# Pooling branch computed in the Q-projection stage in place of the attention stage

## The chip, the cores and the metric

One Trainium2 chip, all 8 cores, one launch, no traffic between cores. Each core computes 2048 rows (a quarter of one of the two sequences) from its own copy of the weights. The time is the device time of the slowest core in microseconds (us).

## What is computed

A decoder block with two gated branches over one normalised input. Cut to what matters:

```python
h = rms_norm(x, norm_gain)
pool_u, pool_z, q, k, v, attn_z, gate_logits = split(h @ w_in)
pooled = causal_multiscale_pool(pool_u)       # group g: trailing mean over 2, 4, 8, 16 rows, minus the row
pooled = einsum('bsgc,gcd->bsgd', pooled, pool_w) * pool_scale      # 4 groups of 128 channels
pool_branch = (pooled * silu(pool_z)) @ w_branch_pool
q, k = apply_rope(q), apply_rope(k)
o = sliding_window_gqa_with_sinks(q, k, v, sinks)    # window 128, 8 query heads on 2 key heads of 64
attn_branch = (o * silu(attn_z)) @ w_branch_attn
merged = sigmoid(gate0) * pool_branch + sigmoid(gate1) * attn_branch
out = rms_norm(x + merged @ w_out, final_gain)
```

D_MODEL is 1024, the sequence 8192, the batch 2; the pool, Q and gate widths are 512, 512 and 2 x 1024.

## The kernel before

A core works on four tiles s = 0 to 3 of 512 rows, each as four 128-row tiles t. All weights stay in SBUF as bf16; activations are kept transposed (channels on partitions), so that a "chunk" (`fm_chunk`, L339) is 8 accumulating matmuls of 128x128 weights by 512 rows into one PSUM bank. Each tile passes five stages, written as Python generators:

- `stage_a1` (norm): loads cos and sin and the x rows, RMS norm on ScalarE (Square, then scaled copy) and GpSimd, transposes on PE, gain on VectorE into hT; V per 128 rows; then the K chunk and its rotary step.
- `stage_a2` (Q): four Q chunks, each followed one chunk later by its rotary step (`rope_chunk`, L349): ScalarE copies the bank to SBUF (L352), PE multiplies by a rotation matrix (L356), VectorE multiplies by sin (L358) and cos (L361), GpSimd adds (L363). Two pairs of buffers take turns (`rope_ring`, L347): qkf with t2, and pA with pB, which the pooling uses too. At its end it does the first half of pooling for group 0.
- `stage_b` (attention): for each 128-row tile t and each of two key heads: scores on PE (L416), exponential on ScalarE (L420), mask on VectorE (L426), product with V on PE (L436); per t the SiLU of attn_z (`z_part`, a chunk on PE, tanh on ScalarE, one operation on VectorE), the division and gating on VectorE (L443 to L452; L448 multiplies the buffer sz), transposes on PE (L463). Pooling is spread through it: first half of group t+1 and second half of group t in tile t.
- `stage_m` (merge): for 8 output chunks oc: gate chunks g0 and g1, tanh on ScalarE, 4 + 4 matmuls for the two branches, VectorE (L640, L644), GpSimd add into mT (L648).
- `stage_o` (output): per 128 rows 16 matmuls (L675), residual on VectorE (L685), Square on ScalarE, final norm (L659), store. Two buffers `ro` take turns; x is loaded again into them.

Pooling of a group has two halves. `pool_a` (L471): a pu chunk on PE, a ScalarE copy to the buffer pu (L475), two small GpSimd copies of the 16 rows of history, g+1 shifted GpSimd adds (L482, L488); it returns the VectorE step `pool_a_fin` (L496, for tile 0 two small ones more), called later. `pool_b` (L508): a pz chunk, tanh (L511), VectorE (L513), a matmul by pool_w (L518) that reads the result of `pool_a_fin`, and VectorE (L520) into gpT, which merge reads. There is one buffer each for pu, pA, pB and spz, and two for pooled.

Every engine runs its instructions in the order in which the program emits them. `drive` (L695) sets that order: it takes one `yield` step of each of its generators in turn. The order by hand gives these stretches; their bounds are read off PE's timeline of the profiled execution:

| stretch | us | generators that take turns |
|---|---|---|
| S0 | 0 to 65.9 | a1(0), then a2(0); weights k, v, pu, q, z, pw, pz load |
| S1 | 65.9 to 154.6 | b(0) with a1(1); a2(1) joins in b(0)'s last part; the late weights load |
| S2 | 154.6 to 229.3 | b(1) with m(0); first norm steps of a1(2) |
| S3 | 229.3 to 274.9 | rest of a1(2), then a2(2), with o(0) |
| S4 | 274.9 to 349.2 | b(2) with m(1); first norm steps of a1(3) |
| S5 | 349.2 to 394.9 | rest of a1(3), then a2(3), with o(1) |
| S6 | 394.9 to 492.4 | b(3) with m(2) and then o(2), two steps of these to one of b |
| S7 | 492.4 to 571.3 | m(3), then o(3) |

`weights_late` (L282: w_bp, w_ba, gate columns, w_out) is emitted behind a2(0) on GpSimd's queue, ahead of S1. x, cos and sin are loaded on SP's queue in program order. A "tail" below is the part of a2 after the last output step, with no other stage taking turns.

Of the kernel before, what the change touches and what calls it, by code (L numbers as in the profile page):

```python
# [7 lines left out]
F32 = mybir.dt.float32  # L8
# [9 lines left out]
W = 512  # L18
# [3 lines left out]
C_K, C_V, C_PU, C_Q, C_Z, C_PZ, C_G0, C_G1 = 0, 128, 256, 768, 1280, 1792, 2304, 3328  # L22
# [79 lines left out]
def build_program(debug_taps=()):  # L102
# [30 lines left out]
    with es:  # L133
# [15 lines left out]
        qkf = sb("qkf", [128, W], F32)  # L149
# [39 lines left out]
        b_sz = [B("sz0")]  # L189
# [149 lines left out]
        def fm_chunk(c0, wkey, hi, n):  # L339
            bk = alloc1()  # L340
            for kc in range(8):
                op("pe", lambda e, kc=kc: e.matmul(bank(bk, n), lhsT=w_in[:, kc, c0:c0 + 128], rhs=hT[hi][:, kc, 0:n],  # L342
                                                   start=(kc == 0), stop=(kc == 7)),
                   reads=[b_w[wkey]] + b_hT[hi][0:max(1, n // 128)], writes=[b_bank[bk]])
            return bk

        rope_ring = [(qkf, t2, b_qkf, b_t2), (pA, pB, b_pA, b_pB)]  # L347

        def rope_chunk(bk, n, dst_ap, dst_bufs, tabs=None, slot=0):  # L349
            cs_, sn_, bcs_, bsn_ = tabs if tabs is not None else (cs, sn, b_cs, b_sn)  # L350
            qf, tf, bqf, btf = rope_ring[slot]
            op("act", lambda e: e.activation(out=qf[:, 0:n], in_=bank(bk, n), func=AF.Copy),  # L352
               reads=[b_bank[bk]], writes=[bqf])
            rel(bk)
            b2 = alloc1()
            op("pe", lambda e: e.matmul(bank(b2, n), lhsT=rm[:, :], rhs=qf[:, 0:n], start=True, stop=True),  # L356
               reads=[b_rm, bqf], writes=[b_bank[b2]])
            op("dve", lambda e: e.tensor_tensor(out=tf[:, 0:n], in0=bank(b2, n), in1=sn_[:, 0:n], op=ALU.mult),  # L358
               reads=[b_bank[b2], bsn_], writes=[btf])
            rel(b2)  # L360
            op("dve", lambda e: e.tensor_tensor(out=qf[:, 0:n], in0=qf[:, 0:n], in1=cs_[:, 0:n], op=ALU.mult),  # L361
               reads=[bqf, bcs_], writes=[bqf])
            op("pool", lambda e: e.tensor_tensor(out=dst_ap, in0=qf[:, 0:n], in1=tf[:, 0:n], op=ALU.add),  # L363
               reads=[bqf, btf], writes=dst_bufs)
# [13 lines left out]
        def z_part(hi, t, zi):  # L378
            bz = alloc1()
            for kc in range(8):  # L380
                op("pe", lambda e, kc=kc: e.matmul(bank(bz), lhsT=hT[hi][:, kc, t * 128:(t + 1) * 128],  # L381
                                                   rhs=w_in[:, kc, C_Z:C_Z + 512], start=(kc == 0), stop=(kc == 7)),
                   reads=[b_w["z"], b_hT[hi][t]], writes=[b_bank[bz]])
            op("act", lambda e: e.activation(out=sz[zi][:, :], in_=bank(bz), func=AF.Tanh, scale=0.5),
               reads=[b_bank[bz]], writes=[b_sz[zi]])
            op("dve", lambda e: e.scalar_tensor_tensor(out=sz[zi][:, :], in0=sz[zi][:, :], scalar=1.0,
                                                       in1=bank(bz), op0=ALU.add, op1=ALU.mult),
               reads=[b_sz[zi], b_bank[bz]], writes=[b_sz[zi]])
            rel(bz)
# [81 lines left out]
        def pool_a(s, g, hi):  # L471
            w = 2 << g
            pi = g % 2
            bk = fm_chunk(C_PU + g * 128, "pu", hi, W)
            op("act", lambda e: e.activation(out=pu[:, 16:16 + W], in_=bank(bk), func=AF.Copy),  # L475
               reads=[b_bank[bk]], writes=[b_pu])
            rel(bk)
            op("pool", lambda e: e.tensor_copy(out=pu[:, 0:16], in_=hist[:, g, :]), reads=[b_hist[g]], writes=[b_pu])
            op("pool", lambda e: e.tensor_copy(out=hist[:, g, :], in_=pu[:, W:W + 16]), reads=[b_pu], writes=[b_hist[g]])
            U = pu  # L480
            N = 16 + W
            op("pool", lambda e: e.tensor_tensor(out=pA[:, 1:N], in0=U[:, 1:N], in1=U[:, 0:N - 1], op=ALU.add),  # L482
               reads=[b_pu], writes=[b_pA])
            cur, curb, oth, othb = pA, b_pA, pB, b_pB
            sh, lo = 2, 1
            while sh < w:
                lo2 = lo + sh
                op("pool", lambda e, cur=cur, oth=oth, sh=sh, lo2=lo2: e.tensor_tensor(  # L488
                    out=oth[:, lo2:N], in0=cur[:, lo2:N], in1=cur[:, lo2 - sh:N - sh], op=ALU.add),
                   reads=[curb], writes=[othb])  # L490
                cur, curb, oth, othb = oth, othb, cur, curb
                sh, lo = sh * 2, lo2
            return lambda: pool_a_fin(s, g, pi, w, N, U, cur, curb, oth, othb)
# [65 lines left out]

        def stage_a2(s):  # L560
            hi = s % 2
            prev = None
            for c in range(4):
                nxt = (fm_chunk(C_Q + c * 128, "q", hi, W), qT[:, c, :], [b_qT[c]], (c + 1) % 2)
                if prev is not None:
                    rope_chunk(prev[0], W, prev[1], prev[2], slot=prev[3])
                prev = nxt
                yield
            rope_chunk(prev[0], W, prev[1], prev[2], slot=prev[3])
            yield  # L570
            pool_a(s, 0, hi)()
            yield

        def chain(*gs):
# [3 lines left out]

        def stage_b(s):
            hi = s % 2  # L580
            gt0 = 1 + 4 * s
            pend_fin = None
            z_part(hi, 0, 0)
            pool_b(0, hi, hi)
            yield
            for t in range(4):
                p0 = cnt["att"] % 2
                cnt["att"] += 2
                att_scores(s, t, 0, p0)
                if t > 0:  # L590
                    z_part(hi, t, 0)
                if pend_fin is not None:
                    att_finish_pe(*pend_fin)
                    pend_fin = None
                yield
                att_scores(s, t, 1, 1 - p0)
                if t > 0:
                    pool_b(t, hi, hi)
                yield ("qfree" if t == 3 else None)
                oa = alloc2()  # L600
                att_pv(s, t, 0, p0, oa)
                pfin = pool_a(s, t + 1, hi) if t < 3 else None
                yield
                att_pv(s, t, 1, 1 - p0, oa)
                gi = cnt["fin"] % 2
                cnt["fin"] += 1
                att_finish_dve(oa, 0, gi)
                if pfin is not None:
                    pfin()
                pend_fin = (hi, t, gi)  # L610
                yield
            att_finish_pe(*pend_fin)
            yield
# [222 lines left out]
```

How the kernel before makes its waits and increments, by code:

```python
        def replay(eng, name):  # L739
            for fn, wl, key, inc in S.streams[name]:
                for k, v in wl:
                    eng.wait_ge(sems[k], v)
                if fn is not None:
                    fn(eng).then_inc(sems[key], inc)
```

## Time and profile before

| | us |
|---|---|
| median of 2 runs | 577.04 (575.03 to 579.05) |
| profiled execution | 572.83 |
| span of its slowest core (core 5) | 571.3 |
| spans of all cores | 567.0 to 571.3 |
| PE busy, that core | 439.8 (77%) |
| VectorE, ScalarE, GpSimd busy | 231.2, 178.5, 164.0 (40%, 31%, 29%) |

Busy shares are means over stretches with different limits, so they are read by stretch. The rows further down are from core 5.

### The profile page before, as it was taken

The page shows a single profiled execution, that of the slowest core. Times are in us where ns is not written, and L with a number is a line of the kernel's source. Part 1 is how long each engine was busy: PE and PEld are TensorE (multiplying, and loading weights), DVE is VectorE, ACT ScalarE, POOL GpSimd, SP SyncE. Part 2 cuts the span into 40 slices and gives each one's busy share as a digit, 9 for nine tenths or more (in the row PEclk, how much of TensorE's full clock was granted, in tenths as well). Part 3 has the DMA queues.
Part 4 walks back from the last instruction along what each step waited for, and adds up shares of the span by engine and source line. Part 5 has one row for each costly group of instructions (what it writes and reads, how often), then busy time and mean ns, then how long its engine had stood idle before and what let it go on. Part 6 is the DMA issues. An engine that isn't in the chain of part 4 may idle for free.

```text
span 571.3 us, 7140 instructions; the slowest of 8 cores (567.0 to 571.3 us)
## 1 busy us (share of the span) xinstructions
PE 439.8 (77%) x2322; PEld 201.4 (35%) x2322; DVE 231.2 (40%) x330; ACT 178.5 (31%) x283; POOL 164.0 (29%) x223
## 2 busy tenths in 40 slices
PE   0129823788999989687999887788999967999860
PEld 0116312333434434343444344333444423444320
DVE  1111512364445562445464443455355335522232
ACT  2332234233237332421345324221343212222020
POOL 4111621033423431224234412134224321212111
PEclk9999955797999999999899999998999979899895
DMA  8994399990122200022304000232000001410032
GB/s 159 205 212 62 83 187 186 168 149 1 32 80 72 77 1 1 2 111 93 129 2 148 1 1 0 75 135 86 1 2 1 0 2 73 178 44 1 1 112 109
DMA packets 18773, 42.58 MB, mean 75 GB/s; under 512 B 1328, under 2 KB 7088, under 8 KB 18736
## 3 DMA queue, kind: packets, MB, share of 16 engines
q0 software_dynamic: 11824, 21.63, 19.2%
q1 hardware_dynamic: 6912, 20.49, 11.2%
q8 instruction: 19, 0.31, 0.2%
q14 instruction: 18, 0.15, 0.1%
HBM read 46.97 MB, written 8.39 MB: 97 GB/s over the span
## 4 chain that ended last, share of the span: by engine, by line
PE 61%; DMA 10%; DVE 9%; POOL 8%; issue 6%; ACT 5%; DVEq 0%; SPq 0%; POOLq 0%; ACTq 0%
PE ps L342 32%; PE ps L675 7%; DMA sb_xa<-x_c 7%; PE ps L632 4%; PE ps L637 4%; PE ps L381 3%; PE ps L356 3%; DVE sb_hT L330 3%; PE ps L416 2%; POOL sb_pB L488 2%; PE ps L370 2%; POOL sb_qT L363 1%; PE ps L436 1%; POOL sb_pA L482 1%; DMA sb_ro<-x_c 1%
## 5 line engine op out<-in xcount | busy, mean ns | idle before, releaser
L342 PE MATMUL ps<-sb_hT,sb_w_in 128*128 128x512 bf16 (+1 forms) x968 | 225.1, 382 | 5.9 <-DVE sb_sg L640 3.4
L342 PEld LDWEIGHTS ps<-sb_hT,sb_w_in 128*128 128x128 bf16 x968 | 92.7, 101 | 119.2 <-issue 26.6
L648 POOL TENSOR_TENSOR sb_mT<-sb_sg 128x512 bf16<-128x512 f32 x32 | 41.7, 1304 | 150.7 <-DVE sb_sg L644 118.5
L675 PE MATMUL ps<-sb_w_out,sb_mT 128*128 128x512 bf16 x256 | 63.9, 402 | 10.0 <-POOL sb_mT L648 6.9
L426 DVE TENSOR_TENSOR sb_PT<-sb_PT,sb_msk 128x1024 bf16<-128x1024 bf16 x32 | 23.6, 738 | 58.3 <-ACT sb_PT L420 58.3
L327 PE MATMUL ps<-sb_idb,sb_xs 128*128 128x128 bf16 x136 | 13.2, 255 | 42.9 <-ACT sb_xs L317 42.9
L640 DVE SCALAR_TENSOR_TENSOR sb_sg<-sb_sg,ps 128x512 f32<-128x512 f32 x32 | 21.9, 685 | 53.3 <-PE ps L632 53.3
L621 ACT ACTIVATE sb_sg<-ps 128x512 f32<-128x512 f32 x32 | 19.1, 596 | 77.2 <-POOL sb_mT L648 47.6
L675 PEld LDWEIGHTS ps<-sb_w_out,sb_mT 128*128 128x128 bf16 x256 | 25.4, 102 | 42.5 <-issue 19.0
L420 ACT ACTIVATE sb_PT<-ps 128x1024 bf16<-128x1024 f32 x32 | 32.7, 1021 | 24.3 <-PE ps L416 24.0
L303 POOL TENSOR_SCALAR sb_st<-sb_st 128x1 f32<-128x1 f32 x33 | 6.2, 188 | 116.4 <-ACT sb_sg L301 61.8
L301 ACT ACTIVATE sb_sg<-sb_ro 128x1024 bf16<-128x1024 f32 x16 | 16.9, 1056 | 70.7 <-DVE sb_ro L685 70.7
L330 DVE TENSOR_TENSOR sb_hT<-ps,sb_cst 128x1024 bf16<-128x1024 bf16 x17 | 20.8, 1222 | 37.2 <-PE ps L327 34.9
L370 PE MATMUL ps<-sb_w_in,sb_hT 128*128 128x128 bf16 x136 | 11.5, 240 | 31.2 <-DVE sb_hT L330 31.2
L659 DVE SCALAR_TENSOR_TENSOR sb_ro<-sb_ro,sb_st,sb_fg 128x1024 f32<-128x1024 f32 x16 | 20.5, 1284 | 33.2 <-POOL sb_st L306 33.2
L632 PE MATMUL ps<-sb_gpT,sb_w_bp 128*128 128x512 bf16 x128 | 32.9, 379 | 0.0
L637 PE MATMUL ps<-sb_goT,sb_w_ba 128*128 128x512 bf16 x128 | 32.8, 379 | 0.0
L381 PE MATMUL ps<-sb_w_in,sb_hT 128*128 128x512 bf16 x128 | 32.8, 402 | 0.0
L685 DVE SCALAR_TENSOR_TENSOR sb_ro<-ps,sb_ro 128x1024 f32<-128x1024 f32 x16 | 19.6, 1222 | 21.8 <-PE ps L675 13.9
L301 ACT ACTIVATE sb_xs<-sb_xa 128x1024 bf16<-128x1024 f32 x17 | 17.9, 1051 | 32.9 <-DMA sb_xa<-x_c 28.5
L626 ACT ACTIVATE sb_sg<-ps 128x512 f32<-128x512 f32 x32 | 19.1, 597 | 28.2 <-PE ps L342 21.0
L327 PEld LDWEIGHTS ps<-sb_idb,sb_xs 128*128 128x128 bf16 x136 | 10.7, 114 | 47.3 <-issue 45.1
(73 smaller groups left out, 478.4 us busy)
## 6 DMA issues: line engine op xcount, KB each, us to landing
sb_xa<-x_c SPq DMA_DIRECT2D x16, 512.0 KB, 7.2
sb_ro<-x_c SPq DMA_DIRECT2D x16, 512.0 KB, 3.6
out_c<-sb_ro POOLq DMA_DIRECT2D x16, 512.0 KB, 3.0
sb_w_in<-w_in_l POOLq DMA_DIRECT2D x4, 1024.0 KB, 36.2
sb_w_in<-w_in_l POOLq DMA_DIRECT2D x2, 2048.0 KB, 40.4
sb_w_out<-w_out_l POOLq DMA_DIRECT2D x1, 2048.0 KB, 57.9
sb_cs<-cosT SPq DMA_DIRECT2D x4, 256.0 KB, 2.8
sb_sn<-sinT SPq DMA_DIRECT2D x4, 256.0 KB, 3.2
```

The source lines that it names most:

```text
L301: op("act", lambda e: e.activation(out=junk_ap, in_=src_ap, func=AF.Square, accum_out=st[:, i:i + 1]), reads=src_bufs, writes=junk_bufs + ...
L327: op("pe", lambda e, kc=kc: e.transpose(out=tp[:, kc * 128:(kc + 1) * 128], in_=xs[xsi][:, kc * 128:(kc + 1) * 128], identity=idb[:, :]), ...
L330: op("dve", lambda e: e.tensor_tensor(out=hT[hi][:, :, t * 128:(t + 1) * 128], in0=tp.rearrange("p (k t) -> p k t", k=8), in1=gain_b, op=A ...
L342: op("pe", lambda e, kc=kc: e.matmul(bank(bk, n), lhsT=w_in[:, kc, c0:c0 + 128], rhs=hT[hi][:, kc, 0:n], start=(kc == 0), stop=(kc == 7)), ...
L370: op("pe", lambda e, kc=kc: e.matmul(bank(bv, 128), lhsT=hT[hi][:, kc, t * 128:(t + 1) * 128], rhs=w_in[:, kc, C_V:C_V + 128], start=(kc = ...
L381: op("pe", lambda e, kc=kc: e.matmul(bank(bz), lhsT=hT[hi][:, kc, t * 128:(t + 1) * 128], rhs=w_in[:, kc, C_Z:C_Z + 512], start=(kc == 0), ...
L420: op("act", lambda e: e.activation(out=PT[pti][:, :, :, :].rearrange("p a j q -> p (a j q)"), in_=S2, func=AF.Exp, scale=0.125), reads=[b_ ...
L426: op("dve", lambda e: e.tensor_tensor(out=PT[pti][:, :, :, :], in0=PT[pti][:, :, :, :], in1=mpair, op=ALU.mult), reads=[b_PT[pti], b_msk], ...
L632: op("pe", lambda e, kc=kc, bp=bp, oc=oc: e.matmul(bank(bp), lhsT=w_bp[:, kc, oc * 128:(oc + 1) * 128], rhs=gpT[hi][:, kc, :], start=(kc = ...
L637: op("pe", lambda e, kc=kc, ba=ba, oc=oc: e.matmul(bank(ba), lhsT=w_ba[:, kc, oc * 128:(oc + 1) * 128], rhs=goT[hi][:, kc, :], start=(kc = ...
L648: op("pool", lambda e, oc=oc: e.tensor_tensor(out=mT[:, oc, :], in0=sg0[:, :], in1=sg1[:, :], op=ALU.add), reads=[b_sg0, b_sg1], writes=[b ...
L675: op("pe", lambda e, kc=kc, half=half, yb=yb, t=t: e.matmul(bank(yb + half), lhsT=mT[:, kc, t * 128:(t + 1) * 128], rhs=w_out[:, kc, half ...
```

## The change

`stage_a2` takes over all pooling work of its tile: behind Q chunk c it does the second half of group c-2 (with the VectorE step of `pool_a_fin` first) and the first half of group c-1; groups 2 and 3 end behind the last Q chunk. `stage_b` keeps no pooling, and tile t = 0 handles its SiLU chunk behind its first scores like the others. Rotary steps no longer share pA and pB: the second pair is sz0 and an f32 view of PT0; for s = 1, whose Q stage begins while attention of tile 0 still uses those two, all steps use the first pair.

```diff
-        rope_ring = [(qkf, t2, b_qkf, b_t2), (pA, pB, b_pA, b_pB)]
+        pt0_f32 = PT[0][:, :, :, :].rearrange("p a j q -> p (a j q)").bitcast(F32)
+        rope_ring = [(qkf, t2, b_qkf, b_t2), (sz[0], pt0_f32, b_sz[0], b_PT[0])]
...
         def stage_a2(s):
             hi = s % 2
+            state = {"pfin": None}
+
+            def pa(g):
+                state["pfin"] = pool_a(s, g, hi)
+
+            def pb_(g):
+                state["pfin"]()
+                pool_b(g, hi, hi)
+
             prev = None
             for c in range(4):
-                nxt = (fm_chunk(C_Q + c * 128, "q", hi, W), qT[:, c, :], [b_qT[c]], (c + 1) % 2)
+                slot = (c + 1) % 2 if s != 1 else 0
+                nxt = (fm_chunk(C_Q + c * 128, "q", hi, W), qT[:, c, :], [b_qT[c]], slot)
                 if prev is not None:
                     rope_chunk(prev[0], W, prev[1], prev[2], slot=prev[3])
+                if c >= 2:
+                    pb_(c - 2)
+                if c >= 1:
+                    pa(c - 1)
                 prev = nxt
                 yield
             rope_chunk(prev[0], W, prev[1], prev[2], slot=prev[3])
+            pb_(2)
+            pa(3)
             yield
-            pool_a(s, 0, hi)()
+            pb_(3)
             yield
...
         def stage_b(s):
             hi = s % 2
-            gt0 = 1 + 4 * s
             pend_fin = None
-            z_part(hi, 0, 0)
-            pool_b(0, hi, hi)
-            yield
             for t in range(4):
                 p0 = cnt["att"] % 2
                 cnt["att"] += 2
                 att_scores(s, t, 0, p0)
-                if t > 0:
-                    z_part(hi, t, 0)
+                z_part(hi, t, 0)
                 if pend_fin is not None:
                     att_finish_pe(*pend_fin)
                     pend_fin = None
                 yield
                 att_scores(s, t, 1, 1 - p0)
-                if t > 0:
-                    pool_b(t, hi, hi)
                 yield ("qfree" if t == 3 else None)
                 oa = alloc2()
                 att_pv(s, t, 0, p0, oa)
-                pfin = pool_a(s, t + 1, hi) if t < 3 else None
                 yield
                 att_pv(s, t, 1, 1 - p0, oa)
                 gi = cnt["fin"] % 2
                 cnt["fin"] += 1
                 att_finish_dve(oa, 0, gi)
-                if pfin is not None:
-                    pfin()
                 pend_fin = (hi, t, gi)
                 yield
```

## Rows read from the trace of the kernel before

**Rows 1.** Cores: span from first to last instruction, mean granted TensorE clock.
```profile
core 5: 571.3 us, clock 0.935
```

**Rows 2.** Windows S1, S2, S3, S6: busy PE, PEld, DVE, ACT, POOL; clock, DMA.
```profile
65.90:154.60 88.70, 57.64 (x311) 26.29 (x310) 35.19 (x62) 29.71 (x45) 26.27 (x36) 0.79 0.71 125
154.60:229.30 74.70, 69.81 (x381) 30.72 (x380) 35.21 (x55) 30.51 (x46) 24.63 (x30) 1.00 0.16 50
229.30:274.90 45.60, 35.01 (x188) 16.71 (x187) 22.04 (x24) 12.83 (x23) 15.38 (x22) 0.96 0.19 71
...
394.90:492.40 97.50, 88.36 (x444) 37.69 (x443) 43.89 (x63) 29.22 (x45) 26.82 (x36) 0.95 0.07 28
```

**Rows 3.** Timeline of PE, end of S3: start, us, operation, [idle before, releaser].
```profile
264.78 1.10 PE L356 MATMUL ps<-sb_qkf,sb_rm 128*128 128x512 f32 x2 [1.60 <-ACT sb_qkf L352]
265.72 1.89 PE L342 MATMUL ps<-sb_hT,sb_w_in 128*128 128x512 bf16 x8
267.44 1.02 PE L356 MATMUL ps<-sb_pA,sb_rm 128*128 128x512 f32 x2
270.53 1.24 PE L356 MATMUL ps<-sb_qkf,sb_rm 128*128 128x512 f32 x2 [2.07 <-ACT sb_qkf L352]
271.56 3.48 PE L342 MATMUL ps<-sb_hT,sb_w_in 128*128 128x512 bf16 x8
274.88 1.89 PE L381 MATMUL ps<-sb_w_in,sb_hT 128*128 128x512 bf16 x8
...
278.35 0.38 PE L518 MATMUL ps<-sb_pooled,sb_pw 128*128 128x512 bf16 x1
278.57 1.67 PE L342 MATMUL ps<-sb_hT,sb_w_in 128*128 128x512 bf16 x7
```

**Rows 4.** Timeline, pooling chains of groups 2 and 3 in S2.
```profile
182.65 0.58 ACT L475 ACTIVATE sb_pu<-ps 128x512 f32<-128x512 f32 x1
187.41 0.69 DVE L496 SCALAR_TENSOR_TENSOR sb_pooled<-sb_pA,sb_pu 128x512 bf16<-128x512 f32 x1 [3.42 <-POOL sb_pA L488]
195.45 0.60 ACT L475 ACTIVATE sb_pu<-ps 128x512 f32<-128x512 f32 x1 [1.26 <-PE ps L342]
201.89 0.69 DVE L496 SCALAR_TENSOR_TENSOR sb_pooled<-sb_pB,sb_pu 128x512 bf16<-128x512 f32 x1 [1.63 <-POOL sb_pB L488]
```

**Rows 5.** Groups by line, ScalarE: xcount | busy, mean ns | idle before.
```profile
L475 ACT ACTIVATE sb_pu<-ps 128x512 f32<-128x512 f32 x16 | 9.5, 595 | 41.1 <-PE ps L342 30.5 <-PE ps L436 8.3 <-PE ps L327 2.2
```

**Rows 6.** Timeline, end of S0 and S1: loads, what waits for them.
```profile
66.89 12.26 SPq L248 DMA_DIRECT2D sb_xa<-x_c  x4
...
68.70 0.84 POOL L251 DMA_DIRECT2D sb_w_bp<-w_bp_l  x1
...
86.86 1.06 ACT L301 ACTIVATE sb_xs<-sb_xa 128x1024 bf16<-128x1024 f32 x1 [7.21 <-DMA sb_xa<-x_c]
...
103.74 1.22 DVE L330 TENSOR_TENSOR sb_hT<-ps,sb_cst 128x1024 bf16<-128x1024 bf16 x1
```

**Rows 7.** Timeline of PE in S2: its waits.
```profile
189.55 1.89 PE L342 MATMUL ps<-sb_hT,sb_w_in 128*128 128x512 bf16 x8 [1.18 <-ACT sb_PT L420]
...
203.33 1.89 PE L342 MATMUL ps<-sb_hT,sb_w_in 128*128 128x512 bf16 x8 [1.69 <-DVE sb_sg L640]
```

**Rows 8.** Windows: the 7 us after S6's longest wait.
```profile
463.30:470.30 7.00, 6.96 (x19) 2.17 (x20) 0.69 (x1) 1.02 (x1) 0.00 (x0) 0.57 0.01 2
```

**Rows 9.** Timeline of PE in S6: two waits.
```profile
463.34 3.57 PE L675 MATMUL ps<-sb_w_out,sb_mT 128*128 128x512 bf16 x8 [4.56 <-POOL sb_mT L648]
...
486.13 3.35 PE L675 MATMUL ps<-sb_w_out,sb_mT 128*128 128x512 bf16 x8 [3.05 <-DVE sb_ro L685]
```

**Rows 10.** Tile sb_xa, all 17 loads, from issue to landing.
```profile
DMA to landing us min/median/max: 3.3/7.0/13.1
```

**Rows 11.** Single lines: duration ns min/median/max, first and last start.
```profile
L448 DVE TENSOR_TENSOR sb_sz<-sb_sz,sb_rden x16: 692/1171/1806, 101.3 to 490.6; 128x512 f32<-128x512 f32 x16
...
L363 POOL TENSOR_TENSOR sb_qT<-sb_qkf,sb_t x8: 1260/1262/2176, 61.0 to 393.9; 128x512 bf16<-128x512 f32 x8
```

## Prediction

> **What bounds the kernel now.** I read the windows of the stretches first, then PE's timeline, then the timelines of the other engines around each place where PE waits. S0 to S7 are the stretches that the section on the kernel defines. In S2 PE is busy 69.8 of 74.7 us at full clock, while VectorE, ScalarE and GpSimd are each busy under half; S4 repeats this to 0.4 us [rows 2]. So attention beside merge is bound by PE. S3 (next tile's norm and Q stage beside output; S5 repeats it) has PE busy 35.0 of 45.6 [rows 2]. S1 is the loosest: 57.6 of 88.7 at clock 0.79, with the late weights on the DMA engines [rows 2]. The reader is to see that the pooling work now lies mostly in S2, S4 and S6, where PE has almost no gap, and that the change puts it behind S1, S3 and S5, after which attention starts.
>
> **What moves.** Per tile, stage B loses the PE work of four pz chunks, three pu chunks and four pool_w matmuls, and stage A2 gains it. A chunk of 8 matmuls takes 1.72 us from its start to the next instruction's (265.72 to 267.44), a pool_w matmul 0.22 (278.35 to 278.57), a rotary matmul 0.94 (264.78 to 265.72) [rows 3]. That is 7 x 1.73 + 4 x 0.22 = 13.0 us a tile, equal on both sides. No matmul is added or removed, so only waits can change the total, and PE's clock with them.
>
> **The new tail of the Q stage.** PE's order is now: q2, rotary 1, pz0, pool_w 0, pu1; q3, rotary 2, pz1, pool_w 1, pu2; rotary 3, pz2, pool_w 2, pu3; pz3, pool_w 3; then attention's first scores. pool_w g waits for VectorE's pooled g, at the end of a chain: ScalarE copy, GpSimd copies, g+1 adds, VectorE. That chain stands in S2: group 3 from 195.45 to 202.58, 7.1 us, and group 2 from 182.65 to 188.10, 5.45 us [rows 4]. It needs 0.3 us more of hand-over. What covers it now is another tile's merge chunks; these are gone in the tail.
> - pool_w 3: 7.1 + 0.3 less one pz chunk of 1.73 = 5.7 us of PE wait, in front of the whole attention stage.
> - Rotary 3 stands right behind pu2 on PE, but its ScalarE copy is queued behind the copy of pu2: two copies of 0.6 [rows 5] and 0.3 = 1.5.
> - pool_w 2: 5.45 + 0.3 less 1.5 + 0.94 + 1.73 = 1.6.
> - pool_w 0 and 1 have q, rotary and pz (4.4 us) as cover. Their chains are bounded below by 3.6 and 4.8, by dropping adds of about 1.2 from group 2's; in-order queues may hold them longer. I take 0.6 each, with 0 and 1.5 as bounds.
> - Rotary 1 keeps today's wait of about 1.6 behind the output stage's Square on ScalarE [rows 3].
>
> The sum is 11.6 us of waits. Today's tail has 1.60 + 2.07, and its last chunk at a low clock took 3.32 in place of 1.72 (271.56 to 274.88) [rows 3]: 5.3 in all. For the clock after the new waits I use S6: a wait of 4.56 was followed by 7.0 us at a mean granted clock of 0.57 [rows 8, 9], between the levels of 1.2 and 2.4 GHz, and (1 - 0.57) x 7.0 = 3.0 us were lost. Waits of 1.18 and 1.69 lost nothing [rows 7]. The wait of 5.7 is nearest to the 4.56, so 3.0. S3 and S5 thus pay 11.6 + 3.0 - 5.3 = **9.3 us each**, beside the 13.0 that another stretch gives back. Bounds: 4 (no clock loss, pool_w 0 to 2 covered) and 14.
>
> **S2 and S4 give back 13.0 and a little more.** The waits of 1.18 and 1.69 [rows 7] come while VectorE, in order, is held by pooled g waiting for GpSimd [rows 4]; that hold is gone. **-2.9 each**, bounds -4.9 (all of PE's idle there) and 0, if scores, exponential, mask and value product lack cover. I take -2.9, since a merge step of 1.73 still stands between all of these.
>
> **S6.** Its wait of 4.56 for the last mT add [rows 9] is partly the pooling chain ahead of that add on GpSimd; about 1 us of it goes. The output steps wait for their two buffers (3.05, [rows 9]) and lose one pz chunk of cover, which costs up to 1.9. I take **0** beyond the 13.0 given back, bounds -5 and +3.
>
> **S0 and S1.** S0 gains 13.0 of work and waits of 12.6 (the tail above without the output stage's, with two more VectorE operations per group in tile 0), and fills some 2 us of today's. It ends near 65.9 + 23.6 = 90. The moved steps issue no DMA, but the five late weight loads stand behind GpSimd's pooling adds: 68.70 becomes about 88 [rows 6]. On SP the next tile's loads wait for rotary 3 and go from 66.89 [rows 6] to about 78. So x tiles 0 and 1 are in before the weights start; ScalarE reaches them only behind the first exponential and SiLU tanh, about 4 us into S1. Tiles 2 and 3 need the buffers freed at about +8 and meet the weights: a load took 3.3 to 13.1 us [rows 10]; I take 10, as the third tile kept ScalarE waiting 7.2 us in this state [rows 6]. The last hT then stands about 26 us into S1. (Today it stands at 105, 39 into S1 [rows 6].) From there I estimate 16 us for the rest of attention at 6 us a 128-row tile (without merge chunks, the exponential and mask set its pace), then the Q stage: 12 chunks, 4 rotary and the small matmuls = 26, waits 10.5, clock 3. S1 ends at 90 + 26 + 16 + 39.5 = 171.5 against 154.6: +17, of which 13.0 is moved work. **Net +4**; bounds -6 and +14. S1's own PE work is the same (one tile's pooling leaves, another's comes).
>
> **Edits costed at nothing.** For tile 1 all rotary steps use one buffer pair; each waits for the add of the one before, 3 us after its matmul, while 6 us of PE work lie between. Without that cover it costs the 2.07 that such a wait takes now [rows 3], three times. The new pair for the other tiles (sz0 and the f32 view of PT0) is free by then. The late weights keep over 80 us from their issue to S2, which first reads them (88 to 171; now 68.70 to 154.60 [rows 2, 6]). The next tile's x is issued 20 us later but read over 20 us into S2 or S4, after loads of 7 us in the median [rows 10]. The last output row's DMA stands behind two pooling adds, and nobody waits for its buffer before the next output stage. Scores ahead of tile 0's z chunk: at most one softmax latency of about 2 us, hidden by z.
>
> **Sum.** +4 (S0, S1), -2.9 x 2 (S2, S4), +9.3 x 2 (S3, S5), 0 (S6, S7) = +17 us. The profiled execution took 572.8 us, 1.5 over its slowest core's span of 571.3 [rows 1], and lies 0.7% under the median of the runs, 577.0. So the forecast is 590 on the profile and **594 us** on the median, 3% slower.
>
> **Rivals.**
> 1. *The clock holds and the loads ease: no measurable change.* If PE keeps full clock across the 5.7 us waits, 3.0 goes at each of three tails, and if x tiles 2 and 3 come in 5 us in place of 10, 5 more: 577 + 17 - 14 = 580 us. For it: waits under 2 us cost no clock [rows 7]. Against: a 2.07 wait did [rows 3].
> 2. *Faster: pooling is what holds VectorE in attention.* Freed of it, S2, S4 and S6 lose all idle time (4.9 + 4.7 + 9.1 [rows 2]) and the 3.0 of clock: -22. That decides if the Q tail costs no more than today's gaps (pool_w 3's 5.7 against 5.3) and S1 is even: 577 - 21 = 556. Against it: the wait for pool_w 3 is fixed by in-order queues and by row durations, and S6's waits are mostly the output's own.
> 3. *More slower: VectorE and GpSimd collide.* GpSimd's rotary add has taken 2.18 us against 1.26, and VectorE's sz multiply 0.69 to 1.81 [rows 11], each beside work of the other. The tail packs both engines' work together. Two such meetings of 0.92 in the chains of each of four tails give +7, so 601.
> The Trainium skill's page SBUF — State Buffer (section "SBUF: two separate sides") makes rival 3 a rule: a VectorE operation with two SBUF inputs and a GpSimd operation that reads SBUF lock each other out for a whole instruction. By that rule the rotary and pooling steps, which the change puts side by side, would meet often, and this speaks against the change; the spread of the two lines agrees with it, but how often they meet in the new order no row shows.
> That the change doesn't do what it says is no case: the order is written by hand.
>
> **How the numbers follow.** A measurement of this kernel tells about 2% (11.5 us) from no change. Forecast 0.50 (0.44 slower, 0.06 within 2%, as its own spread of 586 to 604 crosses 588.6); rival 1 0.28, all within 2%; rival 3 0.14, slower; rival 2 0.08, faster. So 0.08 faster, 0.34 within 2%, 0.58 slower. The range of 576 to 608 takes in rivals 1 and 3 with their bounds and leaves out rival 2 and the far end of rival 3, about 0.15.
>
> **What would show it.** In the changed profile: PE waiting 5 to 6 us at L518's fourth matmul at the end of S0, S1, S3 and S5, then chunks at 3 us or more; S2 near 59 us (with attention's waits of 1 to 2 us gone) and S3 near 68; the late weights issued near 88 and S2 beginning near 171. The prediction is wrong if PE passes pool_w 3 in under 2 us, if S2 shrinks by over 18 us, or if S1 is done before 160.

## The result, and the profile after

The changed kernel takes **611.28 us** (median of 11 runs), the kernel before 574.99 us (10 runs): a ratio of 1.061, 95% interval 1.059 to 1.064. It is slower by 36 us where 17 were forecast: the sign was right, and the time lies 3 us past the range's upper end. The profiled execution has a slowest core of 608.4 us against 571.3 [rows 1]. In some executions of each kernel the cores of one die run at a lower clock and the time is longer (two of the changed kernel's 11, 619 and 672 us, and four of run 1's six); the ratios and the comparisons leave these out.

The windows of the changed kernel, by stretch, are from that core; columns as in [rows 2]: bounds, length, busy us (and instructions) of PE, PEld, VectorE, ScalarE, GpSimd, then granted clock, DMA share, GB/s. S1 is cut in three: up to the last hT, up to the first Q chunk, the Q stage.

```profile
core 1: 608.4 us, clock 0.922
...
53.00:98.30 45.30, 30.15 (x110) 11.79 (x110) 18.63 (x29) 6.84 (x12) 21.22 (x26) 0.90 0.13 36
98.30:130.70 32.40, 16.90 (x99) 8.94 (x99) 10.67 (x14) 13.99 (x21) 5.21 (x11) 0.61 1.01 167
130.70:151.20 20.50, 16.43 (x92) 6.89 (x93) 9.53 (x16) 7.28 (x11) 1.26 (x1) 0.75 1.08 169
151.20:189.80 38.60, 27.06 (x127) 11.18 (x124) 16.29 (x24) 8.31 (x14) 18.07 (x22) 0.98 0.21 57
189.80:251.00 61.20, 59.41 (x321) 25.59 (x321) 27.34 (x44) 25.56 (x38) 10.66 (x11) 0.95 0.11 35
251.00:319.30 68.30, 48.71 (x248) 22.36 (x246) 30.56 (x35) 17.50 (x31) 27.48 (x40) 0.97 0.19 70
...
449.00:531.40 82.40, 76.57 (x385) 32.55 (x385) 34.55 (x50) 25.15 (x38) 13.53 (x16) 0.92 0.07 22
```

| stretch | before | after | difference | forecast |
|---|---|---|---|---|
| S0 | 65.9 | 98.3 | +32.4 | +24.1 |
| S1 | 88.7 | 91.5 | +2.8 | -7.2 |
| S2 | 74.7 | 61.2 | -13.5 | -15.9 |
| S3 | 45.6 | 68.3 | +22.7 | +22.3 |
| S4 | 74.3 | 61.4 | -12.9 | -15.9 |
| S5 | 45.7 | 68.3 | +22.6 | +22.3 |
| S6 | 97.5 | 82.4 | -15.1 | -13.0 |
| S7 | 78.9 | 77.0 | -1.9 | 0 |

The forecast column is the prediction's terms with the 13.0 us of moved work put where it leaves and arrives. S2 to S7 came to +1.9 where -0.2 was forecast; **S0 and S1 came to +35.2 where 16.9 was forecast.** So 18 of the 20 us of error lie in these two. The forecast puts the low clock behind pool_w 3 into S3 and S5; in time it lies at the start of S2, S4 and S6.

PE's timeline at the end of S3, which answers to [rows 3]: start, us, operation, [idle before, releaser]. The changed kernel has these lines one further down (L519 is the matmul by pool_w, L357 the rotary matmul, L382 the SiLU chunk).

```profile
289.78 1.10 PE L357 MATMUL ps<-sb_qkf,sb_rm 128*128 128x512 f32 x2 [1.71 <-ACT sb_qkf L353]
...
293.02 0.38 PE L519 MATMUL ps<-sb_pooled,sb_pw 128*128 128x512 bf16 x1 [0.42 <-DVE sb_pooled L497]
...
300.12 0.38 PE L519 MATMUL ps<-sb_pooled,sb_pw 128*128 128x512 bf16 x1 [0.63 <-DVE sb_pooled L497]
...
303.77 1.10 PE L357 MATMUL ps<-sb_qkf,sb_rm 128*128 128x512 f32 x2 [1.55 <-ACT sb_qkf L353]
...
309.34 0.38 PE L519 MATMUL ps<-sb_pooled,sb_pw 128*128 128x512 bf16 x1 [2.75 <-DVE sb_pooled L497]
...
318.78 0.58 PE L519 MATMUL ps<-sb_pooled,sb_pw 128*128 128x512 bf16 x1 [5.61 <-DVE sb_pooled L497]
319.29 1.03 PE L417 MATMUL ps<-sb_qT,sb_kT 64*128 64x512 bf16 x2
320.25 3.60 PE L382 MATMUL ps<-sb_w_in,sb_hT 128*128 128x512 bf16 x8
323.64 2.64 PE L342 MATMUL ps<-sb_hT,sb_w_in 128*128 128x512 bf16 x8
```

The reader is to see the forecast tail: six waits of 12.67 us in all (forecast 11.6), the last of 5.61 (5.7) in front of the whole attention stage, and behind it a chunk of 3.60 us. The window behind that wait, which answers to [rows 8], has the clock at 0.57, between the levels of 1.2 and 2.4 GHz:

```profile
318.80:326.20 7.40, 7.40 (x19) 2.27 (x19) 2.44 (x4) 1.62 (x2) 0.00 (x0) 0.57 0.00 0
```

The same timeline for tile 0, at the end of S0:

```profile
66.85 0.38 PE L519 MATMUL ps<-sb_pooled,sb_pw 128*128 128x512 bf16 x1 [2.41 <-DVE sb_pooled L505]
...
75.43 0.38 PE L519 MATMUL ps<-sb_pooled,sb_pw 128*128 128x512 bf16 x1 [2.11 <-DVE sb_pooled L505]
75.64 3.27 PE L342 MATMUL ps<-sb_hT,sb_w_in 128*128 128x512 bf16 x8
80.46 1.10 PE L357 MATMUL ps<-sb_qkf,sb_rm 128*128 128x512 f32 x2 [1.55 <-ACT sb_qkf L353]
...
86.34 0.58 PE L519 MATMUL ps<-sb_pooled,sb_pw 128*128 128x512 bf16 x1 [3.05 <-DVE sb_pooled L505]
86.72 5.07 PE L342 MATMUL ps<-sb_hT,sb_w_in 128*128 128x512 bf16 x16
97.82 0.59 PE L519 MATMUL ps<-sb_pooled,sb_pw 128*128 128x512 bf16 x1 [6.04 <-DVE sb_pooled L505]
```

Here each wait for pool_w is longer than in S3 (15.2 us in five waits, with rotary 3 at 1.55 as there), and the clock falls inside the tail already: 3.27 us for 8 matmuls, 5.07 for 16, where full clock gives 1.73 and 3.45. The tail of before at this place has one wait:

```profile
63.23 1.10 PE L356 MATMUL ps<-sb_qkf,sb_rm 128*128 128x512 f32 x2 [1.30 <-ACT sb_qkf L352]
```

Two timelines of S0 say why the first waits are longer, VectorE's and GpSimd's:

```profile
64.39 1.58 POOL L364 TENSOR_TENSOR sb_qT<-sb_qkf,sb_t 128x512 bf16<-128x512 f32 x1 [1.55 <-DVE sb_qkf L362]
...
84.02 1.25 POOL L364 TENSOR_TENSOR sb_qT<-sb_qkf,sb_t 128x512 bf16<-128x512 f32 x1
```

```profile
64.77 1.23 DVE L502 TENSOR_TENSOR sb_pB<-sb_pA,sb_cst 128x16 f32<-128x16 f32 x1
...
84.16 1.67 DVE L497 SCALAR_TENSOR_TENSOR sb_pooled<-sb_pA,sb_pu 128x512 bf16<-128x512 f32 x1 [1.01 <-POOL sb_pA L489]
85.75 0.16 DVE L502 TENSOR_TENSOR sb_pB<-sb_pA,sb_cst 128x16 f32<-128x16 f32 x1
```

A small VectorE step of tile 0 (L502) takes 1.23 us in place of 0.16 and ends with GpSimd's rotary add; the pooled step takes 1.67 in place of 0.69 beside the next add and ends 0.56 behind it. The pooled step's durations over the whole execution (ns min/median/max) show that this second meeting comes in later tiles too, where pool_w 2 waits 2.75 (forecast 1.6):

```profile
L497 DVE SCALAR_TENSOR_TENSOR sb_pooled<-sb_pA,sb_pu x8: 683/1174/1666, 64.2 to 437.2; 128x512 bf16<-128x512 f32 x8
```

Last, ScalarE in S1, where the third x tile keeps it waiting as before [rows 6]:

```profile
116.48 1.06 ACT L301 ACTIVATE sb_xs<-sb_xa 128x1024 bf16<-128x1024 f32 x1 [7.55 <-DMA sb_xa<-x_c]
```

It starts 18 us into S1, and the last hT stands 32.4 us into S1, where 26 were forecast. Behind it attention runs alone; these are its SiLU chunks of two 128-row tiles and PE's waits between them:

```profile
137.84 1.90 PE L382 MATMUL ps<-sb_w_in,sb_hT 128*128 128x512 bf16 x8
141.49 0.38 PE L464 MATMUL ps<-sb_idb,sb_go 128*128 128x128 bf16 x4 [1.75 <-DVE sb_go L453]
...
144.47 0.60 PE L437 MATMUL ps<-sb_vA,sb_PT 128*128 128x65 bf16 x8 [1.71 <-DVE sb_PT L427]
...
145.96 3.60 PE L382 MATMUL ps<-sb_w_in,sb_hT 128*128 128x512 bf16 x8
```

### The profile page after: what moved, and what is told of

Its sections match the earlier page's. It is cut to its first block, busy times and chain, and to the rows that moved or that the text cites. A ratio compares the mean times of both kernels' runs of the same rounds, so it can differ in the third digit from the quotient of the medians.

```text
span 608.4 us, 7112 instructions; the slowest of 8 cores (602.9 to 608.4 us)
## 1 busy us (share of the span) xinstructions
PE 453.7 (75%) x2322; PEld 204.4 (34%) x2322; DVE 237.9 (39%) x330; ACT 177.6 (29%) x283; POOL 163.4 (27%) x223
## 3 DMA queue, kind: packets, MB, share of 16 engines
q0 software_dynamic: 11824, 21.63, 18.2%
## 4 chain that ended last, share of the span: by engine, by line
PE 62%; DVE 10%; POOL 7%; issue 7%; DMA 7%; ACT 5%; DVEq 0%; ACTq 0%; POOLq 0%; SPq 0%
PE ps L342 29%; PE ps L682 7%; PE ps L382 6%; DMA sb_xa<-x_c 5%; PE ps L644 4%; PE ps L639 4%; PE ps L417 3%; PE ps L357 3%; DVE sb_pooled L497 2%; POOL sb_pB L489 2%; DVE sb_hT L330 2%; PE ps L371 2%; POOL sb_pA L489 2%; DVE sb_ro L692 2%; POOL sb_pA L483 1%
## 5 line engine op out<-in xcount | busy, mean ns | idle before, releaser
L342 PEld LDWEIGHTS ps<-sb_hT,sb_w_in 128*128 128x128 bf16 x968 | 94.6, 102 | 113.9 <-issue 21.9
L327 PE MATMUL ps<-sb_idb,sb_xs 128*128 128x128 bf16 x136 | 14.5, 271 | 44.3 <-ACT sb_xs L317 44.3
L628 ACT ACTIVATE sb_sg<-ps 128x512 f32<-128x512 f32 x32 | 19.1, 596 | 79.6 <-POOL sb_mT L655 44.2
L382 PE MATMUL ps<-sb_w_in,sb_hT 128*128 128x512 bf16 x128 | 40.2, 471 | 0.0
L519 PE MATMUL ps<-sb_pooled,sb_pw 128*128 128x512 bf16 x16 | 7.1, 441 | 42.3 <-DVE sb_pooled L497 28.7
L301 ACT ACTIVATE sb_sg<-sb_ro 128x1024 bf16<-128x1024 f32 x16 | 16.9, 1056 | 61.8 <-DVE sb_ro L692 61.8
L666 DVE SCALAR_TENSOR_TENSOR sb_ro<-sb_ro,sb_st,sb_fg 128x1024 f32<-128x1024 f32 x16 | 20.5, 1283 | 33.2 <-POOL sb_st L306 30.6
L692 DVE SCALAR_TENSOR_TENSOR sb_ro<-ps,sb_ro 128x1024 f32<-128x1024 f32 x16 | 19.6, 1222 | 23.7 <-PE ps L682 15.1
L301 ACT ACTIVATE sb_xs<-sb_xa 128x1024 bf16<-128x1024 f32 x17 | 17.8, 1050 | 30.5 <-DMA sb_xa<-x_c 26.3
```

What stands on the lines that cost most here:

```text
L301: op("act", lambda e: e.activation(out=junk_ap, in_=src_ap, func=AF.Square, accum_out=st[:, i:i + 1]), reads=src_bufs, writes=junk_bufs + ...
L327: op("pe", lambda e, kc=kc: e.transpose(out=tp[:, kc * 128:(kc + 1) * 128], in_=xs[xsi][:, kc * 128:(kc + 1) * 128], identity=idb[:, :]), ...
L692: op("dve", lambda e, Y=Y, ri=ri: e.scalar_tensor_tensor(out=ro[ri][:, :], in0=Y, scalar=0.5, in1=ro[ri][:, :], op0=ALU.mult, op1=ALU.add) ...
```

## The experiments

Where nothing else is said, an edit is made to the changed kernel, and no work is added or left out. Ratios are to the kernel before, on the same chip. "First scores" of a tile is the start of its first score matmul on PE, as the median of the 8 cores; in the changed kernel these are 97.8, 189.5, 319.2 and 448.8, in the kernel before 71.4, 160.5, 280.4 and 402.4. In the kernel before a SiLU chunk and the second half of pooling group 0 stand between the start of the attention stage and its first scores (154.6 to 160.5 for tile 1); in the changed kernel nothing does. Rows are from the slowest core of the run.

**1 and 2. Which tiles pay?** Tile 0's pooling alone is moved (e1), or that of tiles 1 to 3 alone (e2); `stage_a2` and `stage_b` of before are kept beside the new ones.

```diff
+        def stage_a2(s):
+            return stage_a2_new(s) if s == 0 else stage_a2_old(s)      # e2: s != 0
+        def stage_b(s):
+            return stage_b_new(s) if s == 0 else stage_b_old(s)
```

> Only tile 0's pooling moves into its Q stage; tiles 1 to 3 keep it in attention. Theory (every exposed Q tail costs about 10 us, and tile 0's start adds a little): S0 ends 31 us later as in the changed kernel, and S1, relieved of tile 0's pooling, takes about 68 us against 88.7 before, so the total is about 586 us against 575. Rival (the start is the whole error: the late weights and x loads of S1 are displaced and S1 doesn't shrink by what it loses): 595 us or more.

> Only the pooling of tiles 1 to 3 moves; tile 0 is as in the kernel before. Theory (tails of about 10 us each, less some 5 us given back at the end): about 600 us against 575, and with the tile-0 kernel the two differences add up to the 36 of the whole change. Rival (the start is the whole error): about 591 us, and the last two attention stretches show nearly all of it.

Measured: 1.027 (1.023 to 1.031), +15.5 us (590.3 and 591.4, two executions), for e1 and 1.053 (1.046 to 1.060), +30.5, for e2: between the two expectations, and past both. In e1 tile 1's unmoved Q stage also has to do all rotary steps in one buffer pair, with no pooling between, and this shows in PE's timeline as waits of 1.93, 1.17 and 3.88:

```profile
161.09 1.53 PE L357 MATMUL ps<-sb_qkf,sb_rm 128*128 128x512 f32 x2 [1.93 <-ACT sb_qkf L353]
...
166.77 1.10 PE L357 MATMUL ps<-sb_qkf,sb_rm 128*128 128x512 f32 x2 [1.17 <-ACT sb_qkf L353]
...
171.75 1.95 PE L357 MATMUL ps<-sb_qkf,sb_rm 128*128 128x512 f32 x2 [3.88 <-ACT sb_qkf L353]
```

With these 7.0 us taken off, tile 0 alone costs about 8.5. That is an estimate: 1.2 of the 7.0 are a wait that the kernel before has there too, and the low clock behind the waits is not taken off. In e2 tile 1's first scores come 21.6 later (182.1 against 160.5) and the start of its attention stage 27.5 later (against 154.6), of which the changed S2 returns 13.5. So tile 1 costs about 14 and tile 0 about 8.5, which fits the +21.7 of S0 to S2 in the changed kernel, and the prediction had them at +1 together (+4, and -2.9 in S2). Tile 2 costs 9.8 (S3 and S4) and tile 3 5.6 (S5 to S7).

**3. Late weights ahead of tile 0's Q stage.**

```diff
-        drive([chain(stage_a1(0), stage_a2(0))])
+        drive([stage_a1(0)])
         weights_late()
+        drive([stage_a2(0)])
```

> The changed kernel with the five late weight loads emitted ahead of tile 0's Q stage, so that they are on the DMA engines while S0 computes and not while S1 loads x. Theory (S1 is slow from the order of ScalarE, from PE's low clock and from missing cover, and the loads cost 5 us at most): 606 to 609 us against 611. Rival (the weights collide with the x loads of S1 and that is what the forecast missed): 600 us or less, with the last hT 10 us earlier in S1.

Measured: 610.62 us, 1.061; no change. The weights are issued 40 us earlier (56.83) but are still loading at 117, and the third x tile is squared at 116.38, as in the changed kernel. The collision was not taken away, so this run tells nothing of it; run 7 asks again.

**4. The last pooling product behind attention's first scores.**

```diff
             pa(3)
+            last_pfin[s] = state["pfin"]
-            yield
-            pb_(3)
             yield
...
                 att_scores(s, t, 1, 1 - p0)
+                if t == 0:
+                    last_pfin[s]()
+                    pool_b(3, hi, hi)
```

> The changed kernel with the second half of group 3 (the step that waits 5.6 us at the end of each Q stage) put behind the first scores of attention, so that scores, the SiLU chunk and a merge chunk stand between pu3 and pool_w 3. Theory (the exposed wait and the low clock behind it are the cost): 4 x 4.5 us of wait and 3 x 3 us of clock go, about 585 us. Rival (the wait goes but only moves to the next late thing, the last rotary add or the exponential): 603 us or more, with a new wait ahead of the first scores.

Measured: 587.02 us, 1.020 (1.018 to 1.022): 24 us come back. PE's timeline at the same place:

```profile
301.81 0.60 PE L417 MATMUL ps<-sb_qT,sb_kT 64*128 64x512 bf16 x2
302.35 1.90 PE L382 MATMUL ps<-sb_w_in,sb_hT 128*128 128x512 bf16 x8
...
309.84 0.38 PE L519 MATMUL ps<-sb_pooled,sb_pw 128*128 128x512 bf16 x1 [1.50 <-DVE sb_pooled L497]
```

The wait falls from 5.61 to 1.50 and the SiLU chunk takes 1.90 us: the clock holds. First scores to first scores, S2 + S3 take 122.3 us (129.5 in the changed kernel, 120.2 before). In S1 the deferred product meets a new wait, of 12.08 us:

```profile
107.67 0.58 PE L519 MATMUL ps<-sb_pooled,sb_pw 128*128 128x512 bf16 x1 [12.08 <-DVE sb_pooled L505]
```

GpSimd has the late weights to issue between the pooling adds and the norm's small steps, ScalarE's scaled copies wait for these, the second exponential stands behind the copies, and VectorE's mask, which waits for the exponential, stands ahead of the pooled step.

**5. The rotary add on VectorE**, which removes the meetings of GpSimd's rotary add with VectorE.

```diff
-            op("pool", lambda e: e.tensor_tensor(out=dst_ap, in0=qf[:, 0:n], in1=tf[:, 0:n], op=ALU.add),
+            op("dve", lambda e: e.tensor_tensor(out=dst_ap, in0=qf[:, 0:n], in1=tf[:, 0:n], op=ALU.add),
```

> The changed kernel with the rotary adds on VectorE in place of GpSimd, so that no rotary add stands between two pooling chains or meets a pooled step. Theory (VectorE's pooled step and the rotary add on GpSimd hold each other up: 1.67 us in place of 0.69, and 1.23 in place of 0.17 for tile 0's small step): pool_w 2 waits 1.6 us in place of 2.75 in S1, S3 and S5, S0's waits shrink by about 3 in all, 603 to 606 us against 611. Rival (the meeting is off the path, or VectorE's extra 0.69 us takes its place): 610 to 613.

Measured: 611.94 us, 1.061 (1.057 to 1.064). S0 gains, with first scores of tile 0 at 94.2 in place of 97.8; but S2 + S3 take 131.1 in place of 129.5, and PE's waits at the end of S3 show why:

```profile
293.28 0.38 PE L519 MATMUL ps<-sb_pooled,sb_pw 128*128 128x512 bf16 x1 [1.22 <-DVE sb_pooled L497]
301.15 0.38 PE L519 MATMUL ps<-sb_pooled,sb_pw 128*128 128x512 bf16 x1 [1.32 <-DVE sb_pooled L497]
309.76 0.38 PE L519 MATMUL ps<-sb_pooled,sb_pw 128*128 128x512 bf16 x1 [2.13 <-DVE sb_pooled L497]
```

pool_w 2 gains 0.6, and pool_w 0 and 1 lose 0.8 and 0.7 to the add that now stands in front of the pooled step. So in S0 some 3 to 5 us come back (from tile 0's K rotary to its first scores 40.6 us, against 43.7 to 45.3 in the runs that leave this stretch as it is; medians of the cores). The edit also takes the add out of GpSimd's queue, so not all of this need be the meetings. In S3 and S5 their removal this way gains nothing, and 603 to 606 us were expected.

**6. PE kept busy through the wait**: 24 matmuls more (5.3 us), without effect on the output, ahead of pool_w 3.

```diff
             bm = alloc1()
+            for _ in range(24 if g == 3 else 0):
+                op("pe", lambda e: e.matmul(bank(bm), lhsT=pw[:, g, :], rhs=hT[hi][:, 0, :], start=True, stop=True),
+                   reads=[b_w["pw"]] + b_hT[hi], writes=[b_bank[bm]])
```

> The changed kernel with 24 more matmuls (into the bank that pool_w 3 then overwrites) ahead of pool_w 3, 5.2 us at full clock, so that PE is busy while it waits for the pooled group. The wait's length stays as it is. Theory (the clock falls because PE idles, and that costs 3.0 us behind each of three waits and some 2 in S1's start): 600 to 603 us against 611, with the first merge chunk of S2, S4 and S6 at 1.73. Rival (the slow stretch behind the wait has another cause): 611 or more.

Measured: 601.73 us, 1.045 (1.040 to 1.049). The wait's time is now filled, and the chunks behind it run at full clock (window of 8 us from there):

```profile
312.00:320.00 8.00, 7.68 (x42) 3.03 (x40) 4.05 (x6) 3.42 (x5) 0.00 (x0) 1.00 0.00 0
```

First scores to first scores, S2 + S3 and S4 + S5 are 3.1 and 3.2 us shorter (126.4 each): the low clock behind the tails of tiles 1 and 2 costs about 3 each, as forecast. It is not so for the other two. S1, which starts behind tile 0's wait, is 4.0 shorter (87.6 in place of 91.6) where "some 2" were expected: ScalarE's first Square starts 3.0 us into S1 in place of 5.1, and the last hT stands 2.2 us earlier. S6 and S7 give nothing back (137.8 and 137.9 from tile 3's first scores to the last PE instruction).

**7 and 8. The late weights behind the fourth x load of S1**, in the changed kernel (e7) and in the kernel before (e8).

```diff
                     norm_cp(*pn)
+                if s == 1 and t == 1:
+                    weights_late()
...
-        weights_late()
         drive([stage_b(0), stage_a1(1)], on_qfree=stage_a2(1))
```

> The changed kernel with the late weight loads emitted behind the fourth x load of S1, so that x has the DMA engines alone. Sending them ahead of tile 0's Q stage told nothing, as they were still loading when S1's x came. Theory (the loads cost what the third tile's wait of 7.5 us shows, less a lone load of about 4): x tiles 2 and 3 come 5 us earlier and S1 is 4 to 6 us shorter, 605 to 607 us against 611. Rival (S1 is set by ScalarE's order and PE's clock alone): 610 to 612.

> The kernel before with the same one step: late weights behind the fourth x load of S1. Theory (the collision is the longest wait of S1 in the kernel before too): the last hT at 95 us in place of 105, 565 to 569 us against 575. Rival (the weights now come late for the first merge chunks): 575 or more, with a new wait for them early in S2.

Measured: e7 606.69 us, 1.052 (1.048 to 1.056), e8 570.21, 0.989 (0.985 to 0.992). In e7 the last hT comes 29.3 us into S1 in place of 32.4, and S1 takes 89.2 in place of 91.6. So the collision of weights and x costs 3.1 us up to the last hT and 2.4 of S1, where 4 to 6 were expected; but the kernel before pays it too, and e8 gains about as much as e7 (its last hT comes at 101.3 in place of 105, where 95 was expected). It does not explain the difference between the two kernels.

**9. Runs 4 and 7 together.**

> Both steps on the changed kernel: group 3's second half behind the first scores, and the late weights behind the fourth x load of S1. Theory (two causes in different places, so they add): 611 - 24 - 5 = 582 us, the 12 us wait for pool_w 3 of tile 0 in S1 shorter as the weight issues no longer stand on GpSimd's queue. Rival (both were paid by the same wait in S1): 586 to 588 us, as with the deferral alone.

Measured: 582.89 us, 1.010 (1.007 to 1.013): the two gains add. Against run 8, which has the same order of loads, the first scores of tile 0 come 17.2 us later (88.6 against 71.4), S1 is as long (84.6 and 84.9), S2 to S5 are 1.5 longer together, and from tile 3's first scores to the last PE instruction 7.5 come back, since 7.4 us of the moved PE work now stand ahead of the first scores. So with both edits nearly all that is left of the loss, 17.2 - 7.5 = 9.7 us, lies in S0's tail.

**10. S1 with PE kept busy**: e7 with 14 matmuls more ahead of each norm transpose of tile 1 and 6 ahead of V, gating transposes and late value products.

> The changed kernel with the late weights behind x (606.7 us before this step), and with further matmuls in S1 at the places where PE waits: 14 ahead of each group of transposes, 6 ahead of each V part, of each output transpose and, from the third 128-row tile on, of the second value product. Theory (S1 is longer than forecast as PE, with no pooling chunks between, runs it at a granted clock of 0.6 to 0.75): clock near 1 in S1 and 599 to 602 us. Rival (S1 waits on ScalarE and VectorE, and PE's clock costs nothing there): 606 us or more, the added matmuls only in the way.

Measured: 611.56 us, 1.060 (1.057 to 1.063), 5 us slower than e7. Windows up to the last hT, up to the first Q chunk, and the Q stage:

```profile
96.50:130.00 33.50, 28.48 (x167) 12.86 (x168) 11.18 (x17) 14.31 (x21) 8.06 (x14) 0.90 0.44 81
130.00:150.00 20.00, 18.33 (x122) 8.27 (x119) 10.67 (x17) 6.92 (x10) 1.27 (x1) 1.00 1.04 159
```

The clock rises from 0.61 to 0.90 and from 0.75 to 1.00, and yet S1 takes 92.1 us, first scores to first scores (e7 89.2). Of the 5 us, 3 lie in S1; the rest lies in S0 and from tile 3 on, where nothing was edited. The run does not settle what the clock costs in S1: the added matmuls stand ahead of the transposes, and the last hT comes 33.4 us into S1 where run 7 has 29.2 (medians of the cores), so a gain of some us can hide behind them.

**11. Waits filled in the kernel before**: e8 with 6 and 8 matmuls more ahead of rotary 1 and rotary 3 of tiles 2 and 3, and 19 ahead of the first output matmul of S6, to hold the clock through the waits of [rows 3, 9].

```diff
             b2 = alloc1()
+            warm(b2, h, nw)       # nw = 6 or 8 for tiles 2 and 3
...
                 yb = alloc2()
+                if s == 2 and t == 0:
+                    warm(yb, 1, 19)
```

> The kernel before with the late weights behind x (570.2 us, 1.1% under the kernel before), and with further matmuls at its waits: 6 and 8 ahead of two rotary matmuls at the end of the Q stages of tiles 2 and 3, 19 ahead of the first output matmul of S6. Theory (waits of 1.6, 2.07 and 4.56 us cost a low clock behind them on top): 1.6 us in S3 and in S5 and 3.0 in S6 come back, 563 to 566 us. Rival (the clock falls anyway, or the time lost there is made up later): 569 to 571.

Measured: 566.6 us, 0.982 (0.978 to 0.985). The last chunk of S3 takes 1.89 us where run 8 has 3.35 behind its wait of 2.08:

```profile
271.95 1.89 PE L347 MATMUL ps<-sb_hT,sb_w_in 128*128 128x512 bf16 x8
```

Against run 8, S4 + S5 are 1.8 shorter and the time from tile 3's first scores on 3.1, which is about what was expected; S2 + S3 are not shorter (120.2 and 120.3). The intervals of the two ratios touch, so the gain over run 8 rests on these rows more than on the times.

**12. Norm of tile 1 ahead of tile 0's attention**, on top of e7.

```diff
+        a1_1 = stage_a1(1)
+        next(a1_1)
-        drive([stage_b(0), stage_a1(1)], on_qfree=stage_a2(1))
+        drive([stage_b(0), a1_1], on_qfree=stage_a2(1))
```

> The changed kernel with the late weights issued behind the fourth x load of S1 (606.7 us in its own run), and with one more edit: the first norm step of tile 1 (loads of cos, sin and two x tiles, two Squares, two scaled copies) is emitted ahead of tile 0's attention, where PE stands about 6 us before its last pooling product, in place of behind the first scores, exponential and SiLU tanh. No work is added or left out. Theory: S1 did not shrink as forecast because ScalarE's order starts the norm chain 4 us or more into S1 and everything behind it (transposes, V, K) waits for that chain; then PE's wait of 3.25 us for the first scaled copy goes, the third and fourth x load start some 7 us earlier, the last hT stands about 23 us into S1 in place of 29, and the time falls to 600 to 602 us. Rival: attention's own chain of scores, exponential, mask and value product with chunks at low clock sets S1's pace; then hT comes earlier but the first scores of tile 1 do not, and the time stays at 605 to 608 us.

Measured: 603.95 us, 1.051 (1.047 to 1.055), between the two expectations. ScalarE's third Square starts 5.3 us into S1 (99.3) in place of 18.2, with no wait for its load:

```profile
104.60 1.06 ACT L301 ACTIVATE sb_xs<-sb_xa 128x1024 bf16<-128x1024 f32 x1
```

The same three windows of S1 in this kernel:

```profile
99.30:120.50 21.20, 12.11 (x85) 7.49 (x85) 9.20 (x12) 9.13 (x14) 5.89 (x10) 0.58 0.53 109
120.50:143.40 22.90, 17.92 (x107) 7.51 (x108) 10.30 (x18) 8.87 (x13) 1.26 (x1) 0.84 1.05 162
143.40:183.90 40.50, 28.73 (x124) 11.54 (x120) 16.91 (x25) 8.60 (x15) 18.06 (x22) 0.94 0.74 137
```

The last hT stands 21.2 us into S1, 11 earlier than in the changed kernel and 5 earlier than forecast, but attention up to the first Q chunk then takes 22.9. Tile 1's first scores gain 4.3 us on e7 (84.9 us of S1 in place of 89.2); the whole gains 2.7, with 2.4 lost again from tile 3 on, where nothing was edited, and the intervals of the two ratios overlap, so it is S1's rows that carry the reading. ScalarE's order is one part of what holds S1, and attention without chunks to fill it is the other.

## Why the prediction was right in sign and wrong in size

- **What moves, and the new tail: right.** The four tails are there as forecast, with pool_w 3's wait 5.6 us (6.0 in tile 0) and the 3 us of low clock behind it; run 6 took away the clock's part alone, run 4 both. Two slips in its sums touch nothing: dropping 1.2 an add from group 2's 5.75 bounds the chains of groups 1 and 0 at 4.55 and 3.35, not 4.8 and 3.6, and rival 2's -22 enters its time as -21.
- **S2 to S7: right within some 2 us, in part by luck.** S2 and S4 lost attention's waits but carry the low clock of the tail before them. S3 and S4 came to +9.8 where 6.4 was forecast, and S5 to S7 to +5.6 where 9.3 was, as S6 and S7 gave 4 us more than forecast; these two errors, each over 3 us, cancel.
- **"S0 and S1: Net +4": the step that failed**; with the moved 13.0 it says +17, and 35 was measured. Its terms, each against the rows above:
  - *S0 ends at 90* (measured 98.3, +8.3). The waits are 15.2 where 12.6 were put, and replace 1.3 of today's instead of "some 2": +3.3. The chunks at low clock inside the tail, 3.27 and 5.07, were not costed: +3.1. The profiled core enters the Q stage 1.65 us later than that of before. Run 5 gets some 3 to 5 us back by taking the rotary add off GpSimd, where it meets VectorE.
  - *The last hT 26 us into S1* (32.4, +6.4). Run 7 gives 3.1 to the weights' collision, run 6 2.2 to the low clock that S1 starts with, and run 12, on top of run 7, 8 to the order on ScalarE; these overlap and do not add. The prediction let it reach x tiles 0 and 1 "about 4 us into S1", and the exponential, the slow SiLU chunk and its tanh held it for over 5, and then two Squares and two scaled copies stand ahead of the buffers for the third and fourth load.
  - *16 us for the rest of attention* (20.5, +4.5; 22.9 in run 12). It was put at 6 us a 128-row tile; between the SiLU chunks at 137.84 and 145.96 lie 8.1, with PE waiting 1.75 and 1.71 for VectorE, and the second of these chunks takes 3.60 at low clock. Neither the waits nor the clock were in the 6 us.
  - *39.5 for the Q stage* (38.6): right.
- The failed step rests on the thought that S1, being loose, would shrink: from 88.7 to 81.5 at equal work. The windows show PE idle there for 31.1 us before (88.7 less 57.6) and 31.1 after (91.5 less 60.4): the rest of S1 gave up what the new tail waits, and no more. One reading fits, argued from the windows and not shown by a run of its own: the pooling chunks stood in waits for x, norm and softmax, and these waits stay when the chunks go.
- None of the prediction's three signs of being wrong appeared (5.6 us at pool_w 3, S2 shorter by 13.5, S1 done at 189.8): each of them looks for a cost smaller than forecast, and none for a larger one.
- **Rival 1** (the clock holds) fell: 0.57 behind each 5.6 us wait. **Rival 2** fell: S2 shrank by 13.5 and not by over 18. **Rival 3** was present: two meetings in tile 0's first groups and one in pool_w 2 of each later tail. Run 5 takes 3 to 5 us off S0 and nothing off the whole, so it is at most a part of the cause; the main cause is the in-order wait for pool_w 3 with the low clock behind it (run 4: 24 of 36 us). The Trainium skill's page SBUF — State Buffer (section "SBUF: two separate sides") calls the port that GpSimd shares with a VectorE step of two SBUF inputs an exclusive lock for the whole instruction; the rows agree, since the VectorE steps of 64.77 and 84.16 end with or behind the adds of 64.39 and 84.02.
- **Open**: in S0, how the 9.7 us that run 9 leaves divide between the single waits and the chunks at low clock. In S1, what would bring the 84.9 us of run 12 down to the forecast's 81.5: attention at low clock and its waits for VectorE were not taken apart. Run 6 gives 4.0 us of S1 to the clock behind tile 0's last wait, run 10 does not settle the rest, and no run has the edits of 6 and 12 together.

## What to carry to other kernels

Before work is moved out of a loose stage, look at what that stage's engine waits for, and count as gain only what the stage can give back: here S1 was to become 7 us shorter and became 3 longer. Work that ends in a long chain over several engines is not to stand last in a stage; its last step goes behind the next stage's first work (run 4: 24 of 36 us for a few lines). Bulk loads that nobody needs yet go behind the small loads that gate the next stage (run 8: 1.1% off the kernel before, with an interval of 0.8 to 1.5%, which is under the 2% that the prediction counts as a sure difference). Where a wait can't be removed, idle matmuls in it can hold the clock (runs 6 and 11), but not where they hold up work that other engines wait for (run 10).

## What was not expected of the hardware

- A VectorE step on 16 elements a partition took 1.23 us in place of 0.16 while a GpSimd add ran, longer than the 0.69 of a step on 512 elements that met none. In run 5, VectorE's own rotary add took 1.36 in place of 0.69 beside GpSimd's last pooling add (ns min/median/max):

```profile
L364 DVE TENSOR_TENSOR sb_qT<-sb_qkf,sb_t x10: 692/693/1356, 65.4 to 437.3; 128x512 bf16<-128x512 f32 x10
```

- The clock fell inside tile 0's tail behind waits of 2.11 and 3.05 (chunks of 3.27 and 5.07 us), while in S3 the chunks at the same places, behind waits of 0.63 and 2.75, ran at full clock (1.89 for 8 matmuls at 300.33, 3.62 for 16 at 309.55). The 5.6 us wait was followed by some 7 us at 0.57 in all three later tails (0.58, 0.57 and 0.56 in the 7.3 to 7.4 us behind it), and by none when it was filled (run 6: 1.00).
